# A two-layer hybrid encoder trunk on eight cores: q and k projected ahead of v and gate, the output stage's first loads and fillers, and the order of the first loads

## The chip, the cores and the metric

The kernel is one program on the 8 cores of one Trainium2 chip. Each core computes one of the eight sequences of the batch, and no core talks to another. The metric is the device time of the slowest core in microseconds (us). A core has five instruction streams: TensorE (PE, matmuls and transposes), VectorE (DVE), ScalarE (ACT), GpSimd (POOL, which also issues the loads that cast float32 weights to bf16, on DMA queue q0) and SyncE (SP, which issues the other transfers, on queue q1). They meet only through semaphores.

## The reference, cut to what matters

```python
for i in range(2):                                   # x: (8, 2048, 1024) float32, one sequence a core
    u = rmsnorm(x) @ w_in[i]                         # 1024 -> 6688
    y_ssd  = ssd(u[..., :2592])    # z, xbc, dt: 5-tap conv, silu, chunked scan (16 chunks of 128) both ways,
                                   # plus skip, times silu(z), grouped rmsnorm
    y_diff = diff(u[..., 2592:4640])  # q,k,v,g of 512 columns; q,k rmsnorm + rope per 64; softmax over 2048 keys,
                                   # p0 - lam*p1, times v, rmsnorm, times silu(g)
    y_na   = na(u[..., 4640:])     # q,k,v,g of 512 columns; 8 heads, window of 8 x 16 on a 32 x 64 grid with bias
    x = x + concat(y_ssd, y_diff, y_na) @ w_out[i]   # 2048 -> 1024
```

## The kernel before

A core's 2048 rows are 16 tiles of 128 rows (`NT`). Each layer runs five stages, and all five streams meet at a barrier between them:

1. **Projection of the differential group and its attention.** For each tile four matmul groups of eight 128x512 matmuls (`prep_proj`, L528; j = 0, 1, 2, 3 for q, k, v, gate). After k, ACT squares q and k (L601), DVE sums per head (L701), POOL takes the root (L724, L727), DVE scales the tile out of PSUM (L672, semaphore `q_t`), then rope on DVE and POOL (L684, L710, L736, L738), a transpose on PE (`prep_turn`, L592) and a copy on ACT (L653). ACT also moves v (L606) and gate through silu (L612). q and k of tile t go to bank pair t mod 2, so q of tile t waits for `q_t` of tile t-2. In DVE's order the scaling of tile t-1 stands behind the sum of tile t. In the first layer the normalised x is made in this stage too: x tile t is loaded by SP (three buffers), squared (L455), scaled (L475), transposed (L485) and copied (L460). The attention's softmax follows (L811, ACT's exp L869, L828).
2. **Projection of the neighbourhood group** (same code) with the decay tables of the scan among its tiles (`dec_pe`, `dec_act`, `dec_dve`). `fill` (L548) issues matmuls into a bank that nobody reads.
3. **Neighbourhood attention** (`na_pe`, L994, L1061), with z's projection (L1022) from its seventh step on.
4. **Convolution and scan states** (L1504, L1523, L1530, L1549).
5. **The output stage**, `mo_pe`, `mo_dve`, `mo_act`, `mo_pool`, `mo_sp`: 32 units u, two to a chunk of 128 rows. PE issues per unit: `yo1` (L1900, forward state, bank 6), the first half of an output product (L1882, eight matmuls), t3 and Y (L1908, L1913, bank 5), `yo2` (L1917, backward state, bank 6 again), the second half (L1882), the decay rows of unit u+2 (`mo_A`, L1863), a transpose of unit u-2 (L1945). DVE takes per unit L1974 (adds x to an output product, semaphore `o_add`), L1983, L1986 (reads `yo1`, semaphore `m_ya`), L1991, L1998 (reads `yo2`), L2006 (semaphore `m_M`, for which `mo_A` waits), and in the first layer every second unit L2013, the scaling of the next layer's input. Output product m starts with unit m+5 (`LAG`), and all of them go through bank 4, so each waits for the `o_add` of the one before.

The order within each stream is written out by hand; nothing is scheduled by a tool. Whatever stands behind a waiting instruction on a stream waits with it, SP's transfers included.

## Time and profile before

| | |
|---|---|
| median of 3 runs | 2264.97 us (2263.27 to 2380.41) |
| the profiled execution's own time | 2266.32 us |
| its span, slowest core (core 6) | 2264.7 us; the others 2241.3 to 2258.0 |
| busy on core 6 | PE 88%, ACT 66%, DVE 60%, POOL 41% |
| mean granted TensorE clock, core 6 | 0.949 |
| layer 1: projection, attention, projection, neighbourhood, convolution, output | starts at 0, 182.6, 446.9, 586.8, 742, 930.3 us |
| layer 2, same | starts at 1173.2, 1300.9, 1564.7, 1702.8, 1858, 2047.5 us |

The median is over runs, the trace is of one execution. A share of busy time is an average over stages that are limited by different things, so each stage is read by itself: which wait ends last there. The granted clock is 1.00 at 2.4 GHz and 0.50 at 1.2 GHz.

### The profile page before, as it was taken

Reading aid. Unit: us, or ns where it says so; the run is one execution under the profiler, and the core shown is the slowest. Engines: PE = TensorE matmul, PEld = TensorE weight load, DVE = VectorE, ACT = ScalarE, POOL = GpSimd, SP = SyncE. Lnnn points to the kernel's source line nnn. Section 1 sums busy time; section 2 is a strip of 40 time slices with the busy share of each in tenths; the row PEclk is TensorE's granted clock in tenths of the full one; section 3 lists DMA queues with packets and bytes.
Section 4 is the critical chain, followed back from the end, with each engine's and each line's share of the span. In section 5 each row is a group of like instructions: output and inputs, shape, how many; then the busy total and the mean of one; then the engine's idle time right before and its main releaser. Section 6 shows DMA issues by size and latency. Waiting matters only on the chain.

```text
span 2264.7 us, 51029 instructions; the slowest of 8 cores (2241.3 to 2264.7 us)
## 1 busy us (share of the span) xinstructions
PE 1986.5 (88%) x16372; PEld 1102.9 (49%) x16372; DVE 1366.9 (60%) x2090; ACT 1499.0 (66%) x2266; POOL 925.6 (41%) x915
## 2 busy tenths in 40 slices
PE   2998999889988998588979999998998889885998
PEld 0455666545555465244434456664545555542443
DVE  2674445446699165688836644543567972666885
ACT  1568999746688466566733499995657865664663
POOL 2783011145412155278836710112452223444774
PEclk8999999989899999689999999998999999996999
DMA  9115000000754665497650050001008437745884
GB/s 185 50 37 78 11 11 9 33 8 6 138 165 132 128 158 153 156 258 231 208 116 1 1 80 12 11 9 36 1 8 189 160 112 132 174 125 175 256 262 149
DMA packets 199590, 235.74 MB, mean 104 GB/s; under 512 B 43036, under 2 KB 152604, under 8 KB 197288
## 3 DMA queue, kind: packets, MB, share of 16 engines
q1 hardware_dynamic: 148808, 199.84, 28.4%
q0 software_dynamic: 50528, 32.64, 11.4%
q8 instruction: 144, 2.36, 0.4%
q14 instruction: 110, 0.90, 0.1%
HBM read 185.65 MB, written 75.76 MB: 115 GB/s over the span
## 4 chain that ended last, share of the span: by engine, by line
PE 64%; issue 9%; DVE 8%; ACT 8%; DMA 6%; POOL 2%; POOLq 1%; ACTq 0%; DVEq 0%; SPq 0%; another core or an unknown queue 0%
PE psall L528 17%; PE psall L828 11%; PE psall L1504 6%; PE psall L811 6%; PE psall L1882 5%; DMA arena<-w_in 4%; PE psall L1530 3%; PE psall L1022 3%; ACT arena L869 2%; DVE arena L2006 2%; ACT arena L1112 2%; PE psall L996 2%; PE psall L1549 2%; PE psall L1523 2%; ACT psall L2082 1%
## 5 line engine op out<-in xcount | busy, mean ns | idle before, releaser
L528 PE MATMUL psall<-arena 128*128 128x512 bf16 x2048 | 474.0, 391 | 58.1 <-DMA arena<-w_in 36.1
L869 ACT ACTIVATE arena<-psall 128x1024 bf16<-128x1024 f32 x512 | 476.8, 1049 | 16.4 <-PE psall L811 15.2
L528 PEld LDWEIGHTS psall<-arena 128*128 128x128 bf16 x2048 | 201.1, 100 | 303.5 <-issue 89.0
L828 PE MATMUL psall<-arena 128*128 128x129 bf16 x4096 | 333.6, 223 | 10.0 <-DVE arena L900 5.5
L828 PEld LDWEIGHTS psall<-arena 128*128 128x128 bf16 x4096 | 236.4, 98 | 136.7 <-issue 132.2
L1882 PE MATMUL psall<-arena 128*128 128x512 bf16 x1024 | 243.9, 383 | 25.8 <-DVE arena L1974 23.0
L1140 DVE TENSOR_TENSOR arena<-arena 128x640 bf16<-128x640 f32 (+1 forms) x256 | 200.2, 817 | 32.0 <-ACT arena L1112 25.4
L811 PE MATMUL psall<-arena 64*128 64x512 bf16 x1024 | 201.5, 386 | 12.9 <-ACT arena L869 9.7
L1468 POOL TENSOR_TENSOR arena<-arena 128x512 bf16<-128x512 f32 x128 | 132.2, 1063 | 170.7 <-ACT arena L1621 131.7
L879 POOL TENSOR_SCALAR arena<-arena 128x4 f32<-128x4 f32 x32 | 15.4, 481 | 449.7 <-DVE arena L918 449.7
L727 POOL TENSOR_TENSOR arena<-arena 128x16 f32<-128x16 f32 x64 | 191.6, 2994 | 9.8 <-POOL arena L724 0.6
L1504 PE MATMUL psall<-arena 128*128 128x512 bf16 x768 | 180.2, 384 | 5.1 <-SPq L392 5.1
L1112 ACT ACTIVATE arena<-psall 128x640 f32<-128x640 f32 (+1 forms) x256 | 167.1, 682 | 22.8 <-PE psall L994 11.5
L601 ACT ACTIVATE arena<-psall 128x1024 f32<-128x1024 f32 x64 | 65.2, 1023 | 153.9 <-PE psall L528 123.8
L1882 PEld LDWEIGHTS psall<-arena 128*128 128x128 bf16 x1024 | 96.9, 98 | 139.1 <-issue 41.3
L1022 PE MATMUL psall<-arena 128*128 128x512 bf16 x512 | 156.6, 390 | 6.1 <-DMA arena<-w_in 5.0
L1163 POOL TENSOR_TENSOR arena<-arena 128x256 bf16<-128x256 f32 x64 | 56.8, 888 | 237.0 <-DVE arena L1153 237.0
L701 DVE TENSOR_REDUCE arena<-arena 128x16 f32<-128x1024 f32 x64 | 77.9, 1219 | 122.0 <-ACT arena L601 121.5
L900 DVE COPY arena<-psall 128x387 f32<-128x387 f32 (+1 forms) x96 | 43.6, 509 | 166.9 <-PE psall L828 166.9
L1698 DVE TENSOR_TENSOR psall<-psall,arena 128x256 f32<-128x256 f32 x224 | 86.2, 427 | 90.9 <-ACT arena L1639 89.2
L996 PE MATMUL psall<-arena 128*128 128x128 bf16 x1064 | 95.9, 219 | 37.5 <-ACT arena L1112 35.7
L672 DVE TENSOR_TENSOR arena<-psall,arena 128x1024 f32<-128x1024 f32 x64 | 78.1, 1220 | 81.0 <-POOL arena L727 81.0
(197 smaller groups left out, 3571.7 us busy)
## 6 DMA issues: line engine op xcount, KB each, us to landing
arena<-x SPq DMA_DIRECT2D x48, 512.0 KB, 5.9
arena<-na_tab SPq DMA_DIRECT2D x16, 1344.0 KB, 7.7
arena<-w_in POOLq DMA_DIRECT2D x20, 1024.0 KB, 20.7
sz_d<-arena SPq DMA_DIRECT2D x64, 256.0 KB, 2.3
xs_d<-arena SPq DMA_DIRECT2D x64, 256.0 KB, 3.4
arena<-xs_d SPq DMA_DIRECT2D x32, 512.0 KB, 4.4
arena<-s_d SPq DMA_DIRECT2D x64, 256.0 KB, 4.9
arena<-sz_d SPq DMA_DIRECT2D x32, 512.0 KB, 5.8
```

The costliest lines, as they stand in the source:

```text
L528: t = e.matmul(out, c.hdnT[:, k, tt * 128:(tt + 1) * 128], w, start=(k == 0), stop=(k == 7))
L727: e.tensor_tensor(out=ss, in0=ss, in1=bc(c.mhalf, [128, 16]), op=ALU.pow).then_inc(c.q_rs, 1)
L811: t = e.matmul(bank, D.qkT[pr, 4 + h, kt * 128:(kt + 1) * 128], D.qkT[pr, h, qb * 512:(qb + 1) * 512])
L828: t = e.matmul(c.bank(4 + bk)[:, off:off + 129], D.Pt[i % 3][:, a * 128:(a + 1) * 128], D.V[:, kt, h, :], start=(kt == 0 and off == 0), st ...
L869: e.activation(out=D.Pt[i % 3], in_=c.psall[:, (i % 2) * 1024:(i % 2 + 1) * 1024], func=AF.Exp).then_inc(c.a_P, 1)
L996: t = e.matmul(c.psall[:, o:o + 128], N.qkT[:, 4 + hh // 2, kcol], c.Qz[hh % 2][:, qcol])
L1022: t = e.matmul(z_bank(c, m), c.hdnT[:, k, tt * 128:(tt + 1) * 128], c.Wz[g][:, k, :], start=(k == 0), stop=(k == 7))
L1112: e.activation(out=N.Tb[n % 3][:, 0:nb * 128], in_=c.psall[:, (n % 2) * 1024:(n % 2) * 1024 + nb * 128], func=AF.Exp).then_inc(c.n_T, 1)
L1140: e.tensor_tensor(out=N.Pb[n % 3][:, 0:nb * 128], in0=N.Tb[n % 3][:, 0:nb * 128], in1=N.tab[hh % 2][:, base * 128:(base + nb) * 128], op=A ...
L1468: e.tensor_tensor(out=S.Xd[d][j][:, :, (x % 2) * 128:(x % 2) * 128 + 128].rearrange("p t (h c) -> p t h c", c=64), in0=S.xst[x % 3][:, 4 * ...
L1504: t = e.matmul(c.bank(tb % 2), cv_w(c, n)[:, k, :], c.hdnT[:, k, tb * 512:(tb + 1) * 512], start=(k == 0), stop=(k == 7))
L1882: t = e.matmul(c.bank(4), lhs, c.Wo[:, k, n * 512:(n + 1) * 512], start=(k == 0), stop=(k == 15))
```

## The change

It does six things.

- **Order of the projections.** A table `ORDER` replaces the fixed q, k, v, gate of a tile: from some tile on, step s projects q and k of tile s and then v and gate of tile s-2; the last step projects v and gate of tiles 14 and 15. The opening steps hold q and k alone. ACT follows the same table. The two late transposes move from attention steps 5 and 9 to 1 and 5.
- **First loads.** SP waits for the k weights before it asks for x tile 3; the parameters of the differential group (among them `cs_tab`) come between x tiles 3 and 4, two zero stores behind x tile 6; DVE makes its tables behind the first scaling instead of ahead of the first tile.
- **Neighbourhood stage.** The first head's bias table is exponentiated one third ahead of the stage and two thirds in it; six filler matmuls stand in its first six steps; four loads of convolution weights move from its start to its third to sixth group; fillers at the end of the projection go from 20, 5, 7 to 0, 6, 7.
- **Output stage, start.** The decay rows of the first two chunks are asked for at the end of the convolution stage, the norm weights of the next layer behind chunk 2; 14 filler matmuls stand at the end of the convolution stage and 2 x 5 in each of the first five units.
- **Output stage, unit.** `yo2` stands ahead of t3 and Y.
- **Output stage, end.** Output products 28 and 30 go to bank 0, and products 28 to 31 wait for the `o_add` of the one before the last.

```diff
@@ hdn_sp
-    diff_par_sp(c, e, 0)
+    e.wait_ge(c.w_qkvg[1], 16)
     for tt in range(3, NT):
         if tt == 4:
+            diff_par_sp(c, e, 0)
+        if tt == 7:
             e.wait_ge(c.s_ceps, 5)
@@ table of the projections
+def proj_order(u):
+    parts = lambda js, *tiles: [(t, j) for t in tiles for j in js]
+    if u == 0:
+        first = [parts(QK, 0), parts(QK, 1), parts(QK, 2), parts(QK, 3) + parts(VG, 0), parts(QK, 4) + parts(VG, 1),
+                 parts(QK, 5) + parts(VG, 2, 3)]
+    elif u == 2:
+        first = [parts(QK, 0, 1) + [(0, 2), (1, 2), (0, 3)], [], parts(QK, 2) + [(1, 3)], parts(QK, 3)]
+    else:
+        first = [parts(QK, 0, 1) + parts(VG, 0), parts(VG, 1), parts(QK, 2), parts(QK, 3)]
+    return first + [parts(QK, s) + parts(VG, s - 2) for s in range(len(first), NT)] + [parts(VG, NT - 2, NT - 1)]
-FILL = {14: 20, 15: 5, 16: 7}
+FILL = {14: 0, 15: 6, 16: 7}
@@ prep_pe
+        if u == 0 and tt < NT:
+            e.wait_ge(c.h_T, tt + 1)
+        for t2, j in ORDER[u][tt][AHEAD[u] if tt == 0 else 0:] if tt <= NT else ():
+            prep_proj(c, e, u, t2, j)
+            if u == 0 and j == 1 and tt + 2 < NT:
                 hdn_turn(c, e, tt + 2)
@@ prep_act
+        if u % 2 == 1 and tt == NT:
+            na_tab_act(c, e, u // 2, 0, 0)
@@ prep_dve
         hdn_scale(c, e, 1)
-        diff_par_dve(c, e, 0)
...
         if rope and p == 0:
-            if u >= 1:
-                diff_par_dve(c, e, u // 2)
+            diff_par_dve(c, e, u // 2)
@@ na_pe
+        if n < ZB:
+            fill(c, e, z_bank(c, 1), 1)
@@ na_act
+            if n in (0, 1):
+                na_tab_act(c, e, l, 0, n + 1)
@@ na_pool
+        if 2 <= q < 6:
+            cv_load(c, e, l, q - 2)
@@ cv_pe, end
+    fill(c, e, c.bank(4), 14)
@@ cv_sp, end
+    e.wait_ge(c.s_rind, 32 * (l + 1))
+    for ci in range(2):
+        mo_rows(c, e, ci)
@@ mo_sp
-    if l + 1 < NL:
-        e.dma_start(out=O.nwb, in_=c.norm_w[l + 1:l + 2, :].partition_broadcast(128)).then_inc(c.o_nw, 16)
...
+            if ci == 2 and l + 1 < NL:
+                e.dma_start(out=O.nwb, in_=c.norm_w[l + 1:l + 2, :].partition_broadcast(128)).then_inc(c.o_nw, 16)
@@ mo_out
+def out_bank(c, m):
+    return c.bank(0 if m > NU - LAG and (m - NU + LAG) % 2 else 4)
-            e.wait_ge(c.o_add, 2 * T + n)
+            e.wait_ge(c.o_add, 2 * T + n - (1 if m > NU - LAG else 0))
@@ mo_pe
         if out_half(u):
             mo_out(c, e, l, *out_half(u), range(8))
+        elif u < LAG:
+            fill(c, e, c.bank(4), 5)
         if u < NU:
+            e.wait_ge(c.m_ya, U + 1)
+            e.matmul(c.bank(6), S.CT[g][:, tok], S.Sc[ci % 3][:, 1, g * 512:(g + 1) * 512]).then_inc(c.m_yo2, 1)
             Y = c.bank(5)
...
-            e.wait_ge(c.m_ya, U + 1)
-            e.matmul(c.bank(6), S.CT[g][:, tok], S.Sc[ci % 3][:, 1, g * 512:(g + 1) * 512]).then_inc(c.m_yo2, 1)
...
         if out_half(u):
             mo_out(c, e, l, *out_half(u), range(8, 16))
+        elif u < LAG:
+            fill(c, e, c.bank(4), 5)
```

Three places where the streams read otherwise now. TensorE, output stage of the first layer, from the end of the convolution stage to unit 1, before (L1863 is `mo_A`, L1900 `yo1`, L1908 t3, L1913 Y, L1917 `yo2`):

```order
L1569 MATMUL psall<-arena 128x128 x4
L1863 MATMUL psall<-arena 128x512 x8
L1900 MATMUL psall<-arena 128x512
L1908 MATMUL psall<-arena 128x512
L1913 MATMUL psall<-arena 128x64 x8
L1917 MATMUL psall<-arena 128x512
L1863 MATMUL psall<-arena 128x512 x4
```

and now (L1878 is `mo_A`, L1920 `yo1`, L561 the filler, L1927 `yo2`, L1932 t3, L1937 Y):

```order
L1576 MATMUL psall<-arena 128x128 x4
L561 MATMUL psall<-arena 128x512 x14
L1878 MATMUL psall<-arena 128x512 x8
L1920 MATMUL psall<-arena 128x512
L561 MATMUL psall<-arena 128x512 x5
L1927 MATMUL psall<-arena 128x512
L1932 MATMUL psall<-arena 128x512
L1937 MATMUL psall<-arena 128x64 x8
L561 MATMUL psall<-arena 128x512 x5
L1878 MATMUL psall<-arena 128x512 x4
```

A unit of the opening has ten more matmuls, and `yo2` is issued two groups earlier. SP's queue at the program's start, before:

```order
L425 DMA arena<-x 128x1024 x2
L746 DMA arena<-diff_qk_norm 128x128
L747 DMA arena<-cs_tab 128x16x128
L748 DMA arena<-diff_lambda 128x256
L749 DMA arena<-diff_subln 128x128
L425 DMA arena<-x 128x1024 [waits h_hb]
L417 DMA s_d<-arena 128x1024 [waits s_ceps]
L418 DMA s_d<-arena 128x1024
L425 DMA arena<-x 128x1024 [waits h_hb] x12
```

and now:

```order
L427 DMA arena<-x 128x1024 x2
L427 DMA arena<-x 128x1024 [waits w_qkvg1,h_hb]
L745 DMA arena<-diff_qk_norm 128x128
L746 DMA arena<-cs_tab 128x16x128
L747 DMA arena<-diff_lambda 128x256
L748 DMA arena<-diff_subln 128x128
L427 DMA arena<-x 128x1024 [waits h_hb] x3
L419 DMA s_d<-arena 128x1024 [waits s_ceps]
```

x tile 4 stands behind the four parameter loads, and all of them behind the k weights. TensorE at the opening of the second layer's first projection, before (L1928 is the transpose of the normalised input, L528 the projections, L592 `prep_turn`):

```order
L528 MATMUL psall<-arena 128x512 x24
L1928 MATMUL psall<-arena 128x128 x8
L528 MATMUL psall<-arena 128x512 x104
L592 MATMUL psall<-arena 128x128 x8
L528 MATMUL psall<-arena 128x512 x32
```

and now:

```order
L530 MATMUL psall<-arena 128x512 x24
L1951 MATMUL psall<-arena 128x128 x8
L530 MATMUL psall<-arena 128x512 x72
L600 MATMUL psall<-arena 128x128 x8
L530 MATMUL psall<-arena 128x512 x32
```

The first `prep_turn` comes after 9 instead of 13 groups: four groups (v and gate of tiles 2 and 3) stand behind it.

## Rows read from the trace of the kernel before

**Rows 1.** Page, part 2: granted clock in 40 slices

```profile
PEclk8999999989899999689999999998999999996999
```

**Rows 2.** Windows, all engines, core 6 (busy us, clock, DMA share, GB/s)

```profile
592.00:609.00 17.00, 16.01 (x105) 8.94 (x104) 10.59 (x18) 9.38 (x15) 2.76 (x3) 0.50 1.32 226
930.20:942.00 11.80, 1.04 (x4) 0.16 (x4) 2.04 (x4) 3.86 (x6) 2.04 (x2) 0.50 0.76 260
942.00:970.00 28.00, 18.46 (x92) 7.24 (x93) 22.40 (x36) 13.60 (x28) 19.27 (x23) 0.50 0.62 187
970.00:974.20 4.20, 4.20 (x13) 1.47 (x12) 1.89 (x3) 3.29 (x6) 2.21 (x2) 0.51 1.09 209
1010.00:1110.00 100.00, 89.14 (x624) 41.93 (x623) 88.75 (x136) 71.91 (x136) 81.01 (x96) 1.00 0.76 236
2110.00:2220.00 110.00, 106.91 (x694) 48.36 (x692) 97.73 (x158) 69.73 (x139) 82.76 (x99) 1.00 0.81 259
```

**Rows 3.** Timeline, one unit of layer 2: start, us, what, [idle before]

```profile
2174.46 0.69 DVE L1998 TENSOR_TENSOR arena<-psall,arena 128x512 f32<-128x512 f32 x1 [0.57 <-PE psall L1917]
...
2176.49 0.39 PE L1863 MATMUL psall<-arena 32*128 32x512 bf16 x2 [0.16 <-DVE arena L2006]
```

**Rows 4.** Timeline, two units of layer 1, DVE and PE

```profile
1067.78 0.69 DVE L1998 TENSOR_TENSOR arena<-psall,arena 128x512 f32<-128x512 f32 x1 [0.48 <-PE psall L1917]
...
1070.89 0.68 DVE L1974 TENSOR_TENSOR arena<-psall,arena 128x512 f32<-128x512 f32 x1
...
1071.93 1.24 PE L1882 MATMUL psall<-arena 128*128 128x512 bf16 x5 [1.17 <-DVE arena L1974]
```

**Rows 5.** Timeline, output products 27 and 31 of layer 2

```profile
2238.41 3.61 PE L1882 MATMUL psall<-arena 128*128 128x512 bf16 x16 [0.72 <-DVE arena L1974]
...
2257.07 3.61 PE L1882 MATMUL psall<-arena 128*128 128x512 bf16 x16 [0.94 <-DVE arena L1974]
```

**Rows 6.** Timeline, output stage of layer 1, start

```profile
931.96 0.36 SPq L1824 DMA_DIRECT2D arena<-xs_d  x1
...
935.80 1.04 PE L1863 MATMUL psall<-arena 32*128 32x512 bf16 x4 [9.45 <-DMA arena<-csp_d]
...
938.11 1.15 ACT L2076 ACTIVATE arena<-arena 128x512 bf16<-128x512 f32 x2 [11.06 <-DMA arena<-xs_d]
...
942.09 1.20 PE L1863 MATMUL psall<-arena 32*128 32x512 bf16 x4 [5.26 <-DVE arena L2006]
...
947.17 1.21 PE L1863 MATMUL psall<-arena 32*128 32x512 bf16 x4 [1.80 <-DVE arena L2006]
```

**Rows 7.** DMA queues, 8 to 14 us: packets, MB, share

```profile
q0 software_dynamic: 328, 0.34, 46.6%
```

**Rows 8.** DMA queues, 38 to 42 us

```profile
q0 software_dynamic: 547, 0.55, 110.1%
```

**Rows 9.** Timeline, program start

```profile
6.71 10.33 SPq L748 DMA_DIRECT2D arena<-diff_lambda  x1
...
62.67 7.12 PE L528 MATMUL psall<-arena 128*128 128x512 bf16 x32
```

**Rows 10.** Timeline, end of the first projection

```profile
167.03 1.02 ACT L601 ACTIVATE arena<-psall 128x1024 f32<-128x1024 f32 x1 [1.97 <-PE psall L528]
...
169.29 1.22 DVE L672 TENSOR_TENSOR arena<-psall,arena 128x1024 f32<-128x1024 f32 x1
...
170.66 7.07 PE L528 MATMUL psall<-arena 128*128 128x512 bf16 x32
...
182.62 2.99 ACT L869 ACTIVATE arena<-psall 128x1024 bf16<-128x1024 f32 x3
```

**Rows 11.** Timeline, second layer, first projection

```profile
1183.84 3.57 PE L528 MATMUL psall<-arena 128*128 128x512 bf16 x8 [5.47 <-DMA arena<-w_in]
```

**Rows 12.** Timeline, end of the second projection

```profile
577.14 4.48 PE L548 MATMUL psall<-arena 128*128 128x512 bf16 x20
...
586.78 0.60 PE L994 MATMUL psall<-arena 64*128 64x128 bf16 x8 [0.24 <-PEq L392]
```

## What the change will do to the time, forecast before it ran

> **What bounds the kernel now.** I read the granted clock first, then busy times by stage, then the timeline around each place that the change touches. TensorE carries most of the chain, so a stage gets shorter in two ways only: PE waits less, or runs its groups at the higher clock. The page's clock row is at full speed nearly everywhere, with dips at the stage borders; the deepest are the slices at 6 tenths, where the output stages begin [rows 1]. There the clock is 0.50 (1.2 GHz) from 930 to 974 us, although from 942 on PE is busy two thirds of the time [rows 2]. Behind that opening the output stage is tight on both engines: PE 89% and DVE 89% busy in layer 1, PE 97% in layer 2 [rows 2]. Its end is serial: products 27 to 31 of layer 2 start from 2238.41 to 2257.07, so every 4.67 us, for 3.61 us of work [rows 5]. The projections are bound by PE: four groups of eight matmuls take 7.07 us [rows 10], and at their ends PE waits for the vector chain. I work against the profiled execution's own 2266.3 us (span 2264.7); the median of the runs shown is 1.3 us below it.
>
> **1. Output stage, opening.** PE's first decay rows start at 935.80 after 9.45 us of waiting for their load, but what sets the pace is xs: asked for at 931.96, behind a norm load and four row loads, it lets ACT go at 938.11; exp, then the masks, then `mo_A` of unit 1 at 942.09 [rows 6]. Now the row loads are under way before the barrier, hidden by the convolution's last DVE work (8 issues, some 0.3 us each; if DVE ended 2 us sooner they would show), and xs is asked for 1.66 us earlier with 0.5 MB less ahead of it, about 2 us. Gain 3.6 us in layer 1; layer 2 has no norm load, so 1.7.
>
> Then the clock. A unit of the opening takes 5.08 us (942.09 to 947.17 [rows 6]), with 1.80 us of PE idle. Ten fillers are 2.16 us at full clock (3.46/16 us each) and 4.3 us at half. At half clock PE's work of 3.3 us becomes 7.6 and the fillers set the pace; at full clock it is 1.7 + 2.2 = 3.9 us and hides under DVE, which needs 4.7 (its 5.08 less the waits for PE). What PE did before the clock rose at 974.2: it worked without a gap from 970.2, 4.20 of 4.20 us [rows 2]. The fillers make it gapless from `mo_A` of unit 1 on, so I let the clock rise about 4 us into the opening. One unit costs 2 more, four save about 0.5 to 0.8 each: minus 0.7; and the first product and its neighbours no longer run 4.2 us at 0.51, minus 2. From the fourth unit on a transpose of unit u-2 is added to PE's part, 0.4 us at half clock that is on the path there and hidden at full clock: minus 1.2. Sum 7.5 us in layer 1, 5 in layer 2 (bounds: 2 and 10 each; below nothing only by the third rival).
>
> The Trainium skill ("TensorE: Matmul & The Clock Gate", "HAM oscillation — how this bites in real kernels") says that waits between short bursts make the clock fall again each time. By that rule the 4.5 us in which PE now waits for the first state load undo the 14 fillers ahead of it; I count nothing for those, and the sum stays.
>
> **2. Output stage, units.** In layer 2 DVE waits 0.57 us for `yo2`, then PE 0.16 us for DVE's masks [rows 3]. t3 and Y stand between the product and `yo2`, 0.45 us; with `yo2` ahead of them DVE starts that much sooner. PE's wait and the one in front of it go, but `o_add` is next (product end, add 0.68, next product), so I take 0.15 of 5.58 us per unit: 27 units, 4 us (0 to 7). In layer 1 every second unit has DVE's extra scaling: PE waits 1.17 us for L1974, DVE had waited 0.48 for `yo2` [rows 4]. The 0.45 us comes off that chain once in two units (in the other one PE is full): 13 x 0.45 = 5.8 us (0 to 9).
>
> **3. Output stage, end.** The four gaps of (4.67 - 3.61) + 0.15 us of pipelining each go: 27 to 31 become 5 x 3.46 + two transposes = 17.8 instead of 22.3 us. Gain 4.5 us in layer 2 [rows 5] and 4.1 in layer 1, where transposes of the normalised input stand between. The loads for the next layer start that much sooner. Late next: the last add and its store, as now.
>
> **4. First projection.** On q0 the weights moved 0.34 MB in 6 us beside the x loads [rows 7], 0.55 in 4 us alone, 137 GB/s [rows 8]. With q1 empty after 14 us, q and k (2.1 MB) are through at 14 + 1.76/0.137 = 27, landed about 30. Then SP asks for x tile 3, the parameters, x tile 4. The third parameter load held SP for 10.33 us [rows 9], so tile 4 is asked for at 39 to 45 and lands at 44 to 60; I take 48. ACT's square of it stands ahead of ACT's square of q, k of tile 1, and PE's transpose of it ahead of q of tile 3. Chain: 1.06 + 1.02 (ACT) + 1.22 + 1.22 (DVE) + tables 5.8 (two of 1.2, four of 0.6, four small) + 1.23 + 1.28 + 1.22 + 1.22 + 1.5 of hand-overs = 16.8: q of tile 3 at 65. From there 58 groups x 1.73 + 24 transposes x 0.44 = 110.9 us; the old end is 177.7 [rows 10], so 66.8 would be even. Up to 2 us at the lower clock take the rest: 0, between -6 and +12. At its end ACT's exp began at 182.62, 4.9 us after PE's last projection [rows 10]; now the vector chain is done before it and v, gate, one copy and the table load remain, 3.5 us: -1.4.
>
> The skill's fit in "DMA: Bandwidth & Descriptors", "Anatomy of one DMA — SWDGE (gpsimd) path", 2.0 us + bytes / 436e3, makes an estimate of 4.4 us for 1.05 MB where the row gives 7.6. By it q and k would land some 6 us sooner and the sum be 6 us lower; the trace disagrees, and I keep the row.
>
> **5. The other projections.** In steps of q and k alone nothing covers the chain from k to q of the next tile: ACT from 167.03, DVE's scaling from 169.29, q at 170.66, 3.7 us after k's end [rows 10]. In the second layer v lands at the old place and gate 0 is still waited for (5.47 us [rows 11]); the step of tile 3 has a hole of 3.3 us, and the groups of v and gate 2, 3 (6.9 us) lie behind q of tile 4, which comes about 3 us sooner. Opening +4.1 against the earlier barrier, +1.3 of lower clock, end -1.4: +4. In the two neighbourhood projections v and gate of tile 2 no longer fill the wait for the convolution weights' transpose: +3.5; at their end 20 + 5 fillers go and the stage border moves: 9.6 us from the last group to the first score (577.14 to 586.78 [rows 12]) become 5.7: -3.9, and two table exponentials (0.88 each) come back in the next stage, +1.7, half of it hidden by z's weights. Next stage at half clock 17 us [rows 2]: fillers may shorten that, -1.5 in layer 1, -0.5 in layer 2. Together -1 and -0.5. The four moved weight loads take POOL 0.9 us of issuing each, on an engine that the page has busy 41%; it only follows DVE in that stage, so nothing; if it did not, 3.6 us a layer.
>
> **Sum.** -(7.5 + 5.8 + 4.1) - (5 + 4 + 4.5) - 1.4 + 4 - 1.5 = -29.8: 2236.5 us on the profiled execution's scale, 2235 to 2236 on the median's.
>
> **Rivals.**
> - *More* (0.10): x tile 4 lands at 44 and the neighbourhood stages keep their clock: -6, -5, -3, and the second layer's hole costs 0: 2218. For it: the low end of the landing above, and fillers that keep PE gapless; against: tile 4 behind four loads.
> - *The wait moves* (0.19): `o_add` and the skewed pair swallow the moved `yo2` (+9.8), and tile 4 lands near 58 (+10): 2256. For it: in layer 2 PE has 3% left; x tile 4 last of five loads.
> - *The clock does not rise* (0.05), the slower one. Place: the five opening units and the holes of the projections. Fillers at half clock set a pace of 7.6 instead of 5.1 us: 5 x 2.5 x 2 = 25, their gain of 8 is lost, and the four openings run some 13 us each at half clock with 3 us lost a time (+12): -29.8 + 45 = +15: 2281. It decides when the clock is still 0.50 at the fourth unit. Against: the rise after 4.2 gapless us [rows 2].
> - *The loads come no earlier* (0.04), since the row loads hold the barrier: 2242.
>
> The forecast has 0.62 and 2226 to 2248 for itself; with the rivals' parts 2221 to 2257 holds 8 in 10. By 2%, about what the measurement tells from no change, faster means below 2219.7: half of the first rival and a tail, 0.07. Slower means above 2310: 0.01. Within: 0.92.
>
> **What would show it.** Clock 1.00 before the fifth unit; units of 4.7 us; `yo2` waits gone, 5.43 us per unit in layer 2; 3.5 us between products 27 to 31; k landed by 31 us, q of tile 3 near 65 with PE idle before; 3.3 us of PE idle ahead of q of tile 4 in layer 2. I am wrong if the output stages together shorten by less than 20 us or the openings move by more than 10.

## Result: where the forecast 30 us went

The changed kernel takes **2254.82 us** (median of eight runs, 2252.78 to 2258.69) and the kernel before 2262.9 us (median of eight, 2259.16 to 2380.41). The ratio is 0.997 with a 95% interval of 0.9959 to 0.9981: faster, but by 0.3%, where I had forecast 1.3%. Within 2% there is no difference. The time lies outside the 2226 to 2248 us that the forecast had for itself and just inside the wider 2221 to 2257. Some executions were disturbed, with the cores of a die at a lower clock (the 2380.41 is one), so ratios and the times of the experiments below are of undisturbed ones: one for e2, two for e1, e9 and e11, three to six for the others, and for e12 no stage times. The profiled execution took 2257.77 us, its span on the slowest core, core 1, 2256.2.

The page of the changed kernel, part 2: busy tenths of PE and the granted clock, in 40 slices.

```profile
PE   2898999979888998798878989998898889987999
PEclk8899999989899999899999999999898999998999
```

The two 6s of [rows 1] are gone. But the second slice is an 8 now, where it was a 9, and so are slices 29 and 31 (1579 to 1636 and 1692 to 1749 us), the neighbourhood projection of layer 2 and the opening of its stage. The two pages show different cores, so a step of one tenth is a hint only. To see what that is worth I cut each trace at the stage borders (first score of an attention stage, last product of an output stage, and so on) and took the mean over the eight cores, since a single core's stage varies by some us:

```
stage (us, mean of 8 cores)             before   after   change   forecast
first projection                         178.4   186.3     +7.9       -1.4
neighbourhood projection + stage, L1     288.2   292.0     +3.8       -1
output stage, L1                         238.9   223.0    -15.9      -17.4
second layer's first projection          131.8   142.2    +10.4       +4
neighbourhood projection + stage, L2     287.8   292.4     +4.6       -0.5
output stage, L2                         215.4   200.7    -14.7      -13.5
attention and convolution, both layers                     -1          0
sum                                     2251.6  2246.9     -4.7      -29.8
```

(The sum has the last add and store too.) The output stages gave 30.6 us against a forecast of 30.9. The projections and neighbourhood stages took 26.7 us, where I had counted on 1.1. The slowest cores of the two profiled executions are 8.5 us apart, which is the runs' 8.1; the means over the cores are 4.7 apart.

**The output stages, in rows.** Windows of core 1 of the changed kernel (columns as in [rows 2]): fillers, first loads, opening, and the two steady stretches.

```profile
935.70:941.60 5.90, 4.58 (x18) 1.73 (x15) 3.42 (x6) 0.96 (x2) 0.00 (x0) 0.77 0.32 77
941.60:945.20 3.60, 0.61 (x4) 0.14 (x4) 1.29 (x2) 0.59 (x2) 0.54 (x1) 1.00 0.86 299
945.20:952.00 6.80, 3.41 (x10) 1.16 (x11) 2.84 (x5) 3.61 (x7) 1.50 (x2) 0.50 0.59 229
952.00:958.00 6.00, 5.78 (x42) 2.43 (x39) 5.38 (x10) 2.73 (x6) 3.53 (x3) 1.00 0.84 277
...
1010.00:1110.00 100.00, 88.60 (x626) 41.52 (x627) 92.50 (x139) 72.01 (x137) 81.93 (x98) 1.00 0.78 247
2110.00:2220.00 110.00, 109.09 (x720) 49.34 (x719) 102.59 (x166) 71.83 (x145) 87.41 (x105) 1.00 0.87 270
```

The clock is 0.50 for part of the first window and for the 6.8 us from 945.2 to 952, where it was 0.50 for 44 us [rows 2]. It is 1.00 behind the 14 fillers, but until 945.2 only, and from 941.6 on PE had 0.61 us of work; it fell while PE waited, and rose for good at 952, 3.4 us behind the second `mo_A` (948.59, the second row below), about as forecast. In layer 2 PE is 99% busy, against 97.

```profile
941.64 0.61 PE L1878 MATMUL psall<-arena 32*128 32x512 bf16 x4 [1.36 <-DMA arena<-csp_d]
...
948.59 1.20 PE L1878 MATMUL psall<-arena 32*128 32x512 bf16 x4 [6.35 <-DVE arena L2029]
```

Layer 2, timeline of core 1: the changed lines are L2021 (was L1998), L1997 (was L1974), L1878 (`mo_A`, was L1863) and L1902 (products, was L1882).

```profile
2172.65 0.69 DVE L2021 TENSOR_TENSOR arena<-psall,arena 128x512 f32<-128x512 f32 x1
...
2174.58 0.60 PE L1878 MATMUL psall<-arena 32*128 32x512 bf16 x4
2174.75 0.69 DVE L1997 TENSOR_TENSOR arena<-psall,arena 128x512 f32<-128x512 f32 x1 [0.22 <-PE psall L1902]
...
2178.08 0.69 DVE L2021 TENSOR_TENSOR arena<-psall,arena 128x512 f32<-128x512 f32 x1 [0.24 <-PE psall L1927]
...
2234.32 3.61 PE L1902 MATMUL psall<-arena 128*128 128x512 bf16 x16 [0.72 <-DVE arena L1997]
...
2238.00 3.62 PE L1902 MATMUL psall<-arena 128*128 128x512 bf16 x16
...
2241.68 10.52 PE L1902 MATMUL psall<-arena 128*128 128x512 bf16 x48
```

DVE waits 0 or 0.24 us for `yo2`, not 0.57, and PE's wait for the masks is gone [rows 3]; two units take 10.66 us, where they took 11.16. The last products stand 3.7 us apart and then without a gap, where they stood 4.67 apart [rows 5].

**The first projection.** Core 1; L530 are the projections (were L528), L457 is ACT's square of an input tile.

```profile
25.70 3.57 PE L530 MATMUL psall<-arena 128*128 128x512 bf16 x8 [3.33 <-DMA arena<-w_in]
...
35.50 3.74 SPq L427 DMA_DIRECT2D arena<-x  x3
...
51.30 1.06 ACT L457 ACTIVATE arena<-arena 128x1024 bf16<-128x1024 f32 x1 [14.64 <-DMA arena<-x]
...
55.95 6.17 PE L530 MATMUL psall<-arena 128*128 128x512 bf16 x16 [16.43 <-DVE arena L672]
...
68.19 4.10 PE L530 MATMUL psall<-arena 128*128 128x512 bf16 x11 [1.14 <-DVE arena L672]
```

k starts at 25.70, earlier than I said. From 35.50 SP asks for x tiles 4, 5 and 6, earlier too; but tile 4 is there only at 51.3. In the meantime ACT waits 14.64 us, and with it everything behind it: q of tile 2 starts at 55.95, q of tile 3 at 68.19, 3.2 us later than forecast. From there the end should come 110.9 us later, at 179.1. PE's last group ends at 185.5: the clock is low until 71.4, and further on there are waits. The next rows are core 1 of the changed kernel at one of them. L477 is DVE's scaling of an input tile, L735 and L737 are GpSimd's part of the rotation, L487 is the tile's transpose.

```profile
123.59 1.35 POOL L735 TENSOR_TENSOR arena<-arena 128x512 f32<-128x512 f32 x1
123.71 2.32 DVE L477 SCALAR_TENSOR_TENSOR arena<-arena 128x1024 bf16<-128x1024 f32 x1
...
124.89 2.28 POOL L737 TENSOR_TENSOR arena<-arena 128x512 f32<-128x512 f32 x1
...
126.28 0.61 PE L487 MATMUL psall<-arena 128*128 128x128 bf16 x8 [0.78 <-DVE arena L477]
```

The same two operations in the kernel before, core 1:

```profile
121.54 1.28 DVE L475 SCALAR_TENSOR_TENSOR arena<-arena 128x1024 bf16<-128x1024 f32 x1
121.67 2.27 POOL L736 TENSOR_TENSOR arena<-arena 128x512 f32<-128x512 f32 x1
```

Before, DVE started 0.13 us ahead and took 1.28, and GpSimd was the one to be a microsecond late. Now GpSimd starts 0.12 us ahead, DVE takes 2.32, GpSimd's next operation (L737) takes 2.28 behind it, and PE waits for DVE: PE's transpose was moved 3.5 us forward, between k and v. Such a wait, 0.93 us with PE's pipelining, comes in every second step, five times.

**The second layer's first projection.** PE, core 1 of the kernel before: v waits 0.80 us for the barrier, gate 2.34 for its weights and q of tile 3 4.09 for L672.

```profile
1162.33 1.89 PE L528 MATMUL psall<-arena 128*128 128x512 bf16 x8 [0.80 <-SPq L392]
...
1169.29 1.89 PE L528 MATMUL psall<-arena 128*128 128x512 bf16 x8 [2.34 <-DMA arena<-w_in]
...
1186.17 9.95 PE L528 MATMUL psall<-arena 128*128 128x512 bf16 x32 [4.09 <-DVE arena L672]
```

The same core of the changed kernel: the waits are 3.81, 4.67 and 3.58, and the one at 1202.49, ahead of q of tile 4, is new.

```profile
1170.55 3.53 PE L530 MATMUL psall<-arena 128*128 128x512 bf16 x8 [3.81 <-DMA arena<-w_in]
...
1181.47 8.37 PE L530 MATMUL psall<-arena 128*128 128x512 bf16 x32 [4.67 <-DMA arena<-w_in]
1193.42 5.30 PE L530 MATMUL psall<-arena 128*128 128x512 bf16 x16 [3.58 <-DVE arena L672]
...
1202.49 1.86 PE L530 MATMUL psall<-arena 128*128 128x512 bf16 x4 [3.33 <-DVE arena L672]
```

### The profile page after: what moved, and what is told of

It reads as the page before. It is cut to its first block, busy times and chain, and to the rows that moved or that the text cites. A ratio compares the mean times of both kernels' runs of the same rounds, so it can differ in the third digit from the quotient of the medians.

```text
span 2256.2 us, 51241 instructions; the slowest of 8 cores (2239.4 to 2256.2 us)
## 1 busy us (share of the span) xinstructions
PE 2000.0 (89%) x16474; PEld 1110.9 (49%) x16474; DVE 1379.4 (61%) x2090; ACT 1499.1 (66%) x2266; POOL 927.2 (41%) x915
## 4 chain that ended last, share of the span: by engine, by line
PE 70%; issue 8%; ACT 7%; DMA 6%; DVE 6%; POOL 2%; SPq 1%; ACTq 0%; POOLq 0%; PEldq 0%; DVEq 0%; PEld 0%
PE psall L530 16%; PE psall L827 11%; PE psall L1902 9%; PE psall L810 6%; PE psall L1511 6%; PE psall L1537 3%; PE psall L1021 3%; DMA arena<-w_in 2%; ACT arena L868 2%; ACT arena L1113 2%; PE psall L995 2%; PE psall L1556 2%; PE psall L1530 2%; PE psall L1878 1%; PE psall L600 1%
## 5 line engine op out<-in xcount | busy, mean ns | idle before, releaser
L530 PE MATMUL psall<-arena 128*128 128x512 bf16 x2048 | 482.3, 394 | 52.5 <-DVE arena L672 31.1
L868 ACT ACTIVATE arena<-psall 128x1024 bf16<-128x1024 f32 x512 | 476.4, 1049 | 15.4 <-PE psall L810 14.1
L530 PEld LDWEIGHTS psall<-arena 128*128 128x128 bf16 x2048 | 202.6, 101 | 298.8 <-issue 91.1
L1902 PE MATMUL psall<-arena 128*128 128x512 bf16 x1024 | 239.8, 379 | 21.3 <-DVE arena L1997 19.2
L878 POOL TENSOR_SCALAR arena<-arena 128x4 f32<-128x4 f32 x32 | 15.4, 480 | 462.1 <-DVE arena L917 462.1
L1902 PEld LDWEIGHTS psall<-arena 128*128 128x128 bf16 x1024 | 92.6, 97 | 128.2 <-issue 34.5
L672 DVE TENSOR_TENSOR arena<-psall,arena 128x1024 f32<-128x1024 f32 x64 | 78.1, 1220 | 78.0 <-POOL arena L726 77.9
```

The costliest lines, as they stand in the source:

```text
L530: t = e.matmul(out, c.hdnT[:, k, tt * 128:(tt + 1) * 128], w, start=(k == 0), stop=(k == 7))
L868: e.activation(out=D.Pt[i % 3], in_=c.psall[:, (i % 2) * 1024:(i % 2 + 1) * 1024], func=AF.Exp).then_inc(c.a_P, 1)
L1902: t = e.matmul(out_bank(c, m), lhs, c.Wo[:, k, n * 512:(n + 1) * 512], start=(k == 0), stop=(k == 15))
```

## The experiments

Theory: the output-stage part works as forecast, and the other parts each cost something that I had at zero or too low. Rival: the output stages' gain is in part only moved, since the loads of the next layer's weights are asked for at the last product. I split the change, then looked into each part. Times of stages are means over the eight cores of one profiled execution for each kernel. Kernels that have a stage's code in common still differ there: the unchanged neighbourhood stage of layer 1 lies between 147.0 and 150.3 us, the changed output stage of layer 1 between 223.0 and 225.2.

### The output-stage part alone

```diff
 kernel before, with of the change only
+mo_rows(c, e, ci) for the first two chunks ahead of the barrier; norm load behind chunk 2
+fill(c, e, c.bank(4), 14) behind the convolution; 2 x 5 in units 0 to 4
+yo2 ahead of t3 and Y; out_bank(c, m); o_add one step looser at the end
```

> The kernel before with the output-stage part of the change alone: row loads of the state ahead of the barrier, norm load later, fillers at the convolution's end and in the opening units, yo2 first, two banks at the end. Projections and neighbourhood stages as before. Theory (the output stages gave what they should, medians of the eight cores: 16 us in layer 1 and 14.5 in layer 2, and the projections took it back): second layer's first projection stays within 2 us of its 132.0, so 28 to 30 us faster than before, about 2234. Rival (the shorter end only uncovers the loads of v and gate, which are asked for at the last product): that projection grows by 5 to 6 us without any new order, about 2241.

Measured: 2231.07 and 2233.26 us, where the kernel before, run beside it, took 2257.64 to 2264.23. The output stages take 223.4 and 200.7 us, as in the whole change; the first projection 178.0, the neighbourhood stages 147.9 and 147.5. **One part of the change is worth 28 us, the rest costs some 20.** The second projection is 135.0 and not 131.8, between the two expectations. PE, core 1:

```profile
1158.68 2.33 PE L528 MATMUL psall<-arena 128*128 128x512 bf16 x8 [2.81 <-DMA arena<-w_in]
...
1166.68 3.57 PE L528 MATMUL psall<-arena 128*128 128x512 bf16 x8 [1.25 <-DMA arena<-w_in]
1172.37 10.48 PE L528 MATMUL psall<-arena 128*128 128x512 bf16 x40 [2.12 <-ACT arena L612]
```

The v weights are waited for now, which they were not before. Over the nine kernels with the new output stage and the old order of that projection the stage was 131.6 to 135.0, 133.9 by mean: the rival is right for some 2 us of the 10.4. (The kernel before was profiled once, so these 2 us are no firmer than that spread; the wait for the v weights is in the rows.)

The same kernel once more, for an interval:

> The kernel before with the output-stage part of the change alone, once more, for an interval. Theory: 2231 to 2234 us, 28 to 30 faster than before, 20 to 23 faster than the whole change. Rival (the second projection and the neighbourhood stages, which start at other moments now, lose part of it in other executions): 2240 or more.

Measured: 2232.92, 2235.81 and 2237.32 us; ratio 0.989 (0.987 to 0.9911). The intervals of this and of the whole change do not touch. It beats both kernels.

### All but the order of the projections

```diff
 whole change, but
+ORDER, FILL, LATE and first loads as in the kernel before
```

> The changed kernel with the old order of the projection groups, the old fillers at the neighbourhood projections' ends and the old first loads; output stages, table exponentials, fillers in the z bank and the moved convolution weight loads as changed. Theory (the neighbourhood stages, 3.3 and 4.3 us longer by mean, pay for the two exponentials and the four loads): 5 to 7 us above the run with the output stages alone. Rival (their growth is lower clock that follows the new order of the projections): within 2 us of that run.

Measured: 2238.23 us in a single execution, 4 to 6 us above the output-stage runs. The neighbourhood stages are 154.7 and 152.0 with the old order, so their growth does not follow the new one: the theory holds. Over six kernels with these stages as before the change, and the kernel before among them, they are 148.5 and 147.9 by mean, and over five with them as changed 152.5 and 152.4. 4 us each.

### The neighbourhood stage: exponentials, fillers, weight loads

```diff
 e6: output-stage part, and
-            if u % 2 == 1 and tt == NT - 1:
-                for j in range(3):
-                    na_tab_act(c, e, u // 2, 0, j)
+        if u % 2 == 1 and tt == NT:
+            na_tab_act(c, e, u // 2, 0, 0)
+            if n in (0, 1):
+                na_tab_act(c, e, l, 0, n + 1)
 e5: output-stage part, and
-        for j in range(4):
-            cv_load(c, e, l, j)
+        if 2 <= q < 6:
+            cv_load(c, e, l, q - 2)
```

> Output-stage part of the change, and of the rest only the table exponentials moved: the first behind the projection's last steps, the second and third between the first scores of the neighbourhood stage. No filler in the z bank, weight loads and projection order as before. Theory (ACT sets the pace of the opening, each exponential there is 0.88 us that was hidden): 1.8 to 2.8 us longer per neighbourhood stage, nothing gained at the end of the projections as long as their 32 fillers stand: 4 to 5 us above the output-stage run. Rival (fillers in the z bank cost it at the lower clock): under 1 us each.

> Output-stage part of the change, and of the rest only the move of the four convolution weight loads from the start of the neighbourhood stage to its steps 2 to 5. Theory (the moved loads hold GpSimd where DVE's groups wait for it, 20 to 30% into the stage, where the changed order of that stage loses 2 to 4 us): neighbourhood stages 2 to 3 us each above the 147.9 and 147.5 of the output-stage run, 5 us slower than it. Rival (GpSimd has room; the loss comes with the exponentials and the fillers): under 1 us each.

> Output-stage part of the change, and the two neighbourhood projections as changed with what belongs to them (new order, fewer fillers, table exponentials and z-bank fillers in the next stage); weight loads and the other two projections as before. Theory (order and fewer fillers cancel, within 1 us a projection; the stage behind pays 1.8 to 2.8): 4 to 6 us above the output-stage run. Rival (the stage's loss was the moved weight loads): neighbourhood stages within 1 us of 147.7, kernel within 2 us of the output-stage run.

A total is too coarse for these, so I took the time at which PE had done 5%, 20% and 25% of the stage's score matmuls, layer 1, mean of the cores (in layer 2 the times are within 1.0, and the last column has 8.4 for the whole change and 10.0 for e5):

```
                                   5%     20%    25%    20 to 25%
output-stage part alone            4.2    29.0   36.7      7.7
+ exponentials moved (e6)          6.1    29.7   37.3      7.6
+ fillers, new projection (e8)     7.0    32.0   39.3      7.3
+ weight loads moved alone (e5)    4.2    29.1   38.3      9.2
whole change                       7.0    31.5   41.2      9.7
```

The exponentials cost 1.9 us at the opening, of which most is made up later: e6's stages take 147.8 and 148.8. The six fillers cost another 0.9 us there, since ACT sets the pace and PE is late for it; e2, with the fillers and the old projection, has 7.0 as well, so it is not e8's new order. Three rows of core 1 of the whole change:

```profile
591.01 0.94 ACT L1100 ACTIVATE arena<-arena 128x896 f32<-128x896 f32 x1
591.62 0.39 PE L561 MATMUL psall<-arena 128*128 128x512 bf16 x1
...
592.33 0.95 ACT L1100 ACTIVATE arena<-arena 128x896 f32<-128x896 f32 x1
```

e8 took 2235.78 to 2236.65 us, ratio 0.9882 (0.9863 to 0.9902); its projections 141.3 and 140.5, its stages 149.8 and 150.2: some 2 us above the output-stage runs, where the theory said 4 to 6 and the rival within 2. e6 took 2231.45 to 2236.44, ratio 0.9873 (0.9841 to 0.9905), so the 4 to 5 us expected of it are not there. e5 took 2231.73 to 2240.11, 0.9882 (0.9856 to 0.9909), so the 5 us expected in the total do not show, and its stages are 149.3 and 149.5, where 2 to 3 more were expected than 147.9 and 147.5; the loss between 20 and 25% is its own, 9.2 us and 10.0 in layer 2. I had put that on GpSimd's time. The rows (core 2) say otherwise: ACT's exponential of the third head's table waits for the table's load, which runs beside two of the moved loads.

```profile
609.97 0.58 SPq L1178 DMA_DIRECT2D arena<-na_tab  x1
612.45 0.93 POOL L1480 DMA_DIRECT2D arena<-w_in  x1
616.98 0.93 POOL L1480 DMA_DIRECT2D arena<-w_in  x1
620.36 0.95 ACT L1099 ACTIVATE arena<-arena 128x896 f32<-128x896 f32 x1 [2.38 <-DMA arena<-na_tab]
```

So I issued the same four loads further apart.

```diff
 e13: as e5, but
-        if 2 <= q < 6:
-            cv_load(c, e, l, q - 2)
+        if q in (2, 6, 10, 14):
+            cv_load(c, e, l, q // 4)
```

> As the run with the weight loads moved, but at the third, seventh, eleventh and fifteenth group of the neighbourhood stage in place of the third to sixth. Theory (256 KB twice beside the third bias-table load make it land some 2.4 us late for ACT): ACT's wait for that table goes, the step from 20 to 25% of the stage's scores takes 7.8 us as in the output-stage run and not 9.2 to 10, stages 147.9 and 147.5 within 1. Rival (0.93 us of GpSimd for each load where DVE's groups follow): the stages stay at 149.4, since as many loads are issued.

Measured: 7.3 and 8.0 us between 20 and 25%; ACT's wait for the third table, mean of 16, is 0.47 us, against 1.81 in e5, 0.55 in the output-stage run and 1.49 in the whole change. The stages take 148.6 and 148.2. In core 2:

```profile
602.99 0.58 SPq L1178 DMA_DIRECT2D arena<-na_tab  x1
611.07 0.94 ACT L1099 ACTIVATE arena<-arena 128x896 f32<-128x896 f32 x1
```

The same number of loads costs nothing in this step when they are spaced, so it is the table that lands late beside them, and not a price of each issue on GpSimd. The totals of the stages, 149.3 and 148.6, are too near for their spread to show it. The kernel took 2234.05 to 2237.5 us, ratio 0.9879 (0.9862 to 0.9895), level with e5; an effect of 1 us a stage is below what the end-to-end times tell.

### The first projection

```diff
 e3: whole change, but
-        if tt == 4:
+        if tt == 5:
             diff_par_sp(c, e, 0)
 e4: whole change, but in the first projection
-            if u == 0 and j == 1 and tt + 2 < NT:
-                hdn_turn(c, e, tt + 2)
+        if u == 0 and tt + 2 < NT:       # behind v and gate of the step
+            hdn_turn(c, e, tt + 2)
```

(ACT's copy moves with the transpose.)

> The changed kernel, x tile 4 asked for ahead of the four parameter loads (at about 26.5 us and not at 35.5). Theory (q of tile 2 waits for x tile 4, which landed at 51.2, through ACT's and DVE's queues): tile 4 lands by 40, q of tile 2 starts by 45 and not at 56, q of tile 3 by 62 and not at 68; first projection 5 to 8 us shorter, and the kernel with it. Rival (the queue is full with the weights, and the parameters, now later, hold the tables instead): q of tile 3 within 2 us of 68, no gain.

> The changed kernel, in the first projection the transpose of the input tile stands behind v and gate of its step, as before the change, and not between k and v. Theory (in the changed kernel PE waits 0.93 us for DVE's scaling of that tile in every second step, five times, since the transpose was moved 3.5 us forward): these waits go, 4 to 5 us shorter. Rival (DVE's steps set the pace of the step whatever the place): waits come back at another group, under 1 us.

e3: stage 181.9 us in place of 186.3; kernel 2251.44 to 2255.06, ratio 0.9966 (0.9953 to 0.9979). Core 1, SP's request for x tiles 3 and 4, PE, and the DVE row that holds it:

```profile
26.77 0.98 SPq L427 DMA_DIRECT2D arena<-x  x2
...
44.30 5.43 PE L530 MATMUL psall<-arena 128*128 128x512 bf16 x16 [3.32 <-DVE arena L672]
...
50.94 0.20 DVE L756 TENSOR_SCALAR arena<-arena 128x64 f32<-128x64 f32 x1 [6.78 <-DMA arena<-diff_subln]
...
63.37 6.13 PE L530 MATMUL psall<-arena 128*128 128x512 bf16 x16 [1.14 <-DVE arena L672]
```

q of tile 2 comes 11.7 us sooner, q of tile 3 4.8: the last parameter load, now behind tile 4, is what DVE waits for. Both statements hold in part. e4: stage 182.6; kernel 2250.14 to 2252.75, ratio 0.9963 (0.9946 to 0.998); the steady steps take 7.80 us on every step, and DVE's scaling still 2.31. With 3.7 us in the stage, just under the 4 to 5 expected, the theory holds. The intervals of e3, e4 and the whole change overlap: it is the stage times that tell these effects.

Then both mends, in the kernel with the output-stage part alone:

> Output-stage part of the change and the new first projection with two mends, x tile 4 ahead of the parameters and the input's transposes behind v and gate; all else as before the change. Theory (each mend gave 4 us by itself and they add): first projection 178 us, equal to the old order's 177.4, so the kernel is level with the output-stage run, within 2 us. Rival (with q and k early and no hole left, the 8 us that the weights' arrival costs the old order show): 172 or less, 5 us faster than the output-stage run.

Measured: first projection 177.1 us; kernel 2229.57 and 2234.97, ratio 0.9877 (0.9847 to 0.9907). The ten kernels with the old order have 177.8 by mean. So the mends add up, and what they reach is the old time: q and k are early, and PE is idle for 30.1 us in place of the output-stage run's 32.9, but the clock is low for 27 us of the stage in place of 16.

### The second layer's first projection

```diff
 e7: output-stage part, and ORDER[2] as changed, with the two late transposes that belong to it
 e14: whole change, but in proj_order(u), u == 2
-    [...], [], parts(QK, 2) + [(1, 3)], parts(QK, 3)]
+    [...], [], parts(QK, 2) + [(1, 3)]]
+    ... parts(QK, s) + parts(VG, s - 1) for s in range(3, NT)
```

> Output-stage part of the change, and the new order of the groups in the second layer's first projection alone. Theory (two holes of 3.3 to 3.6 us ahead of q of tiles 3 and 4 and the lower clock behind them, 1.5 given back at the end): that projection 142 us against 135.0 of the output-stage run, kernel 7 us above it. Rival (its 10.4 us came from the other projections' changes and from the loads): within 2 us of 135.

> The whole change, but in the second layer's first projection v and gate of tile 2 stand behind q and k of tile 3 (a lag of one tile, not two). Theory (nothing covers the chain from k to the next q in that step: 3.3 us, and the clock falls behind it): 4 to 5 us shorter, 137 to 138 in place of 142.2. Rival (the wait for the gate weights and DVE's tables sets when the steady steps begin): under 1.5 us.

e7: stage 141.6 us; kernel 2237.84 to 2242.88, ratio 0.9901 (0.9881 to 0.992). Against the output-stage run PE's idle time grows from 11.1 to 16.1 us and the time at the low clock from 11.5 to 16.6. So the new order of this stage by itself makes 7 to 8 of the 10.4 us. e14: stage 137.6; the hole ahead of q of tile 4 is gone, the one ahead of q of tile 3 stays and in this core is 5.84 us:

```profile
1194.75 8.53 PE L530 MATMUL psall<-arena 128*128 128x512 bf16 x32 [5.84 <-DVE arena L673]
```

The stage is where the theory had it; the kernel's 2252.1 to 2256.63 us, ratio 0.9961 (0.9947 to 0.9974), do not show it beyond their spread (the mean span of its cores is 2245.1, that of the whole change 2247.4).

### Inside the output stage

```diff
 e9:  output-stage part without its fillers
 e10: output-stage part with yo2 behind t3 and Y
```

> The output-stage part of the change without its fillers (14 behind the convolution, ten in each of the first five units), all else of that part kept. Theory (DVE's chain sets the pace of the opening at either clock: 34.7 us before and 34.0 after with 10 us at the low level in place of 35): opening within 1 us of 34.2, the units up to 1 us longer where they begin at the low level, 0 to 3 us in all against the run with fillers. Rival (my forecast's terms of 3.9 and 3.3 us for the clock): 7 us slower than with fillers.

> The output-stage part of the change with the product yo2 behind t3 and Y again, all else of that part kept. Theory (the units' gains of 5.9 and 7.4 us are the moved yo2): units back to 157 to 158 in layer 1 and 139 to 140 in layer 2, 11 to 13 us slower than with yo2 first. Rival (they come from the higher clock in the first units and from the second bank): units within 3 us of 152.4 and 132.4.

I cut the output stage at DVE's line behind `yo2` (L1998 before), whose 32 instances mark the units:

```
us, mean of 8 cores         to 1st   1st-6th  6th-10th  10th-32nd  to last product   sum
L1  before                   18.8      28.6      25.3      140.5        25.7        239.0
L1  output-stage part        17.2      24.5      23.5      136.4        21.8        223.4
L1  no fillers (e9)          16.4      28.4      23.6      136.7        21.8        226.9
L1  yo2 in old place (e10)   17.8      25.0      25.0      140.2        21.3        229.3
L2  before                   17.4      28.5      22.3      122.8        24.4        215.4
L2  output-stage part        17.0      24.6      21.3      117.3        20.4        200.7
L2  no fillers (e9)          16.1      28.5      21.4      117.3        20.4        203.7
L2  yo2 in old place (e10)   17.3      25.0      22.2      122.6        20.0        207.2
```

e9 took 2238.76 and 2241.32 us, ratio 0.9911 (0.9887 to 0.9935). My theory fell and the rival, my own forecast, is right: the fillers are worth 3.5 and 3.0 us net, 3.9 each in the opening units, less 0.8 that the 14 ahead of it cost. I had read an opening of 34.7 and 34.0 us in the two kernels and overlooked that its border, the first product, stands in the units that get shorter behind it. Windows of e9, core 1:

```profile
930.00:963.00 33.00, 18.71 (x92) 7.29 (x93) 23.14 (x37) 17.69 (x34) 21.60 (x25) 0.50 0.72 225
963.00:975.00 12.00, 12.00 (x71) 5.23 (x69) 9.42 (x16) 6.93 (x14) 7.91 (x10) 0.86 1.09 234
```

Without fillers PE is 57% busy and stays at 0.50 for the whole opening. e10 took 2244.2 to 2247.82, ratio 0.9936 (0.9916 to 0.9955), and the theory holds: `yo2` is worth 5.9 and 6.5 us over the stage. In e10's layer 2 (core 4) DVE waits for it as before the change:

```profile
2151.54 0.69 DVE L2014 TENSOR_TENSOR arena<-psall,arena 128x512 f32<-128x512 f32 x1 [0.68 <-PE psall L1932]
```

### Do the causes add up?

> The whole change with four mends: x tile 4 ahead of the parameters, the input's transposes behind v and gate, the lag of one, the weight loads spaced. Theory (8 + 4.5 + 2 x 1.7): 16 us below the changed kernel, 2239, that is still some 5 us above the output-stage run, for the fillers and exponentials in the neighbourhood stages. Rival (the causes overlap, as what one hole gives is lost at the next): 2244 or more.

Measured: 2238.37, 2241.88 and 2242.53 us, ratio 0.9908 (0.9888 to 0.9928), where 2239 was expected: first projection 178.3 (whole change 186.3), second 136.0 (142.2), neighbourhood stages 150.8 and 150.2 (151.3 and 152.0). The missing time is found to within 3 us. The step from 20 to 25% of the scores is back at 7.4 and 7.1 us, but the neighbourhood stages as a whole give less than the 1.7 each that was expected. Against the output-stage part alone some 2 us are left over in the second projection and some 5 in the neighbourhood stages with their fillers and exponentials, and the change is not faster anywhere.

## Why the prediction was wrong, step by step

The output stages' terms held, 30.6 us of 30.9. What failed is the price of the other steps, which the sum had at 1.1 us and which measured 26.7: a transpose's move and four weight loads stood at nothing, x tile 4's landing and the waits and low clock of the second projection were sized too small.

1. **Output stage, opening: near in sum.** Forecast 7.5 and 5. Measured to the sixth unit: 6.0 and 4.2 in the whole change (16.9 + 24.5 against 18.8 + 28.6; 17.2 + 24.5 against 17.4 + 28.5). The clock terms (3.9 and 3.3) measured 3.9 each in the units; the loads, forecast at 3.6 and 1.7, gave 2.4 and 1.3 (e9), of which the 14 fillers take back 0.8. Units of 4.7, 4.6 and 4.9 us as forecast. The 14 fillers are undone by the wait behind them: the windows have 1.00 until 945.2, then 0.50, and the wait is 6.35 us. With the rule of the Trainium skill on waits between short bursts ("TensorE: Matmul & The Clock Gate", "HAM oscillation — how this bites in real kernels") this trace agrees.
2. **Units: 5.8 and 4 forecast, 5.9 and 6.5 measured in sum** (columns 6th to 32nd; 5.3 and 6.2 of it by e10). In layer 1 a pair of units got 0.37 us shorter (140.5 and 136.4 for 11 pairs) where I had 0.45. In layer 2 a unit takes 5.33 us by mean, not 5.43: `o_add`, which was to swallow two thirds of the 0.45, lets 0.25 through.
3. **End: 4.1 and 4.5 forecast, 3.9 and 4.0 measured.** What I left out is that the weights of v and gate, asked for at the last product, are now waited for: some 2 us in the next projection.
4. **First projection: 0 less 1.4 forecast, +7.9 measured.** One mechanism was the one written down, tile 4 holding q of tile 3, and its size was off: it was asked for at 35.5, ahead of the 39 to 45 that I had, but took 15.7 us, landed at 51.3 and not at 48, and q of tile 3 came 3.2 us late. A step that the forecast lacks did the rest: a transpose moved 3.5 us forward meets DVE's scaling, 0.93 us five times (e4: 3.7 us). And the clock, for which I had up to 2 us, is low for 13.6 us more than before, by mean; how much of that PE spent waiting anyway was not taken apart. From q to k the trace shows 6.9 us for 1.05 MB (18.79 to 25.70), near the row's 7.6. The fit of the Trainium skill ("DMA: Bandwidth & Descriptors", "Anatomy of one DMA — SWDGE (gpsimd) path"), by which I had an estimate of 4.4 us, disagrees with this trace too.
5. **Second layer's first projection: +4 forecast, +10.4 measured.** The hole of 3.3 us ahead of q of tile 4 measured 3.33, with its clock 4.6 (e14). Mis-sized are the waits for the weights (3.81 and 4.67 us for v and gate, where 0.80 and 2.34 stood) and the clock: 18.8 us at the low level in place of 6.0, for which I had 1.3 us of cost.
6. **Neighbourhood: -1 and -0.5 forecast, +3.8 and +4.6 measured.** The forecast's own terms for layer 2, 3.5 - 3.9 + 0.9 - 0.5, come to 0 and not to -0.5. The projections' part came to +0.6 and +0.3, where 3.5 - 3.9 = -0.4 stood for each. Three steps behind it failed. The four moved weight loads stood at nothing, which counted GpSimd's issue and not what they do to a load beside them: ACT waits 1.3 us more for a table. The fillers in z's bank, forecast at -1.5 and -0.5 for the clock, cost 0.9 at the opening, and the clock of the stage is low for no shorter than it was (15.4 us against 14.5 in layer 1, 15.8 against 11.5 in layer 2). The exponentials cost 1.9 at the opening, near the forecast's 1.7, and little at the stage's end. The parts taken singly (e5 and e8) add up to 2.1 and 3.9 us of the 4.0 and 4.5 by which the stages grew; what is left in layer 1 is within the spread of the unchanged stages, and its cause stays open.

Of the rivals, "the wait moves" came nearest with its 2256, and for a reason of its own: tile 4 was late by a third of what it says, and `o_add` swallowed nothing. Of my two marks of being wrong the one on the output stages was not hit; the other, openings that move by more than 10 us, was hit if the second projection as a whole counts as one (+10.4).

## What to carry over

- Measure a bundle of edits by its parts: one part of this one was worth 28 us and the others cost 20, which the total of 8 hides. The cheap way is a table by stage over all cores, then one run per part.
- Where an operation is moved forward on the engine that sets the pace, its source must be early too: the slack that hid a slow DVE step was the distance that the move took away.
- A load that is moved has a price on every queue: look for transfers that land just in time in the stretch that it is moved to, and not at the issuing engine alone.

## What the runs showed of the chip

- **DVE and GpSimd on two inputs each.** DVE's scaling takes 1.28 us in 14 of 16 tiles before the change and 2.31 in 11 of 16 after it; GpSimd's half of the rotation 1.27 or 2.27. Whichever starts second, by 0.1 us, ends a microsecond late. Where GpSimd is the first, its other half then starts while DVE's scaling runs and takes 2.27 in turn, so both engines lose a microsecond; where DVE is the first, GpSimd alone does. The Trainium skill ("SBUF — State Buffer", "Who interferes with whom") says that a DVE instruction with two SBUF inputs contends with a GpSimd instruction that reads SBUF, over a shared pair of ports that is an exclusive lock, and that the order of issue decides who blocks. This trace agrees. An edit elsewhere changed who comes first. In e4 the scaling is as slow and PE's waits are gone, so it takes the transpose's move to make them; no run here has the move without the slow scaling, so how much of the 0.93 us is the ports' was not shown.
- **A load of 0.5 MB took 15.7 us** (x tile 4, 35.5 to 51.2) among weights, small parameter pieces, the zero stores and x tiles 5 and 6, asked for right behind it, where x loads at the end of layer 1's output stage take 4.1 us. Between 39 and 47 us the sync queue moved 61 to 93 GB/s at 180 to 200 ns a packet, against 168 GB/s and 107 ns in the 4 us ahead of it. In e3, asked for at 27.2 us and ahead of the parameters, it takes 10.3 us. Which of the neighbours does how much was not tried.
- **The clock is no goal by itself.** The opening at full clock is 3.9 us shorter of 28.5, though some 35 us at half clock became 10 (e9 against the output-stage run): DVE's chain sets most of it.
